# First norm's scale applied when the first products are read out, the start's loads re-ordered, and the forget table built earlier and head by head

## What was changed

- Segment k=0 no longer works on normalised x. ScalarE rounds `h * gain` into `x_hi` and VectorE puts the remainder into `x_lo` while the tiles are still being transposed; the factor `rstd` is multiplied in by VectorE as each unit of `fox_in` is read out of PSUM (`normed_out`, and `gate_out` for the gates, whose sigmoid ScalarE then takes in place). The gain comes from one small transpose at the start. `norm_sum` runs behind unit 0.
- The weights of unit 0 are split in two halves (`start_hi`, `start_lo`), so that the first four k-tiles can be used ahead of the others. x is loaded in two halves of its columns, behind only the identity table and the meta tokens; the other tables are loaded through GpSimd's queue once unit 0's weights are there.
- The forget logits use `h` and weights that GpSimd has multiplied by the gain; they stand behind unit 1 with the transposes of the vector tables. Their negation and cumulative sums are done within the last pair of units of segment k=0.
- GpSimd fills `c_diag` with 16 instructions of 272 columns, one per head, instead of one of 4,352. `small_done` is gone; `head_sums` waits on `vec_ready` 4. VectorE no longer waits for `c_diag`, and its small columns and memsets are done earlier.

The diff, cut to its core:

```diff
         def _(sp):
-            sp.dma_start(const_f[:], dram["const_f"]).then_inc(x_landed, 16)
+            sp.dma_start(const_f[:, 0:P], dram["const_f"][:, 0:P]).then_inc(x_landed, 16)
             sp.dma_start(x_tok[0:META, 0, :], dram["meta_tokens"]).then_inc(x_landed, 16)
-            sp.dma_start(x_tok[:, 1:3, :], dram["x"].rearrange("b (s p) d -> p (b s) d", p=P)).then_inc(x_landed, 16)
+            for n, landed in ((0, x_landed), (1, x_second_landed)):
+                half = slice(n * (D // 2), (n + 1) * (D // 2))
+                sp.dma_start(x_tok[:, 1:3, half], dram["x"].rearrange("b (s p) d -> p (b s) d", p=P)[:, :, half]).then_inc(landed, 16)
...
# ScalarE
-            split_hi(0, 0, UNIT)
+            def first_tiles_hi(g):
+                act.wait_ge(h_ready, 2 * g + 2)
+                for k in range(2 * g, 2 * g + 2):
+                    ins = nc.scalar.activation(x_hi[:, k, :], h[:, k, :], ACT.Copy, scale=first_gain[:, k:k + 1])
+                ins.then_inc(x_hi_ready, 1)
+
+            act.wait_ge(gain_ready, 1)
+            for g in range(3):
+                first_tiles_hi(g)
+            act.wait_ge(raw_landed[0], 16)
+            nc.scalar.activation(w_hi[0][:, 0:UNIT // 2], raw[0][:, 0:UNIT // 2], ACT.Copy).then_inc(start_hi, 1)
+            first_tiles_hi(3)
+            nc.scalar.activation(w_hi[0][:, UNIT // 2:UNIT], raw[0][:, UNIT // 2:UNIT], ACT.Copy).then_inc(hi_ready, 1)
             split_hi(0, 1, UNIT)
             act.wait_ge(const_set, 1)
             for g in range(4):
-                act.wait_ge(h_ready, 2 * g + 2)
                 nc.scalar.activation(sq[:, 2 * g:2 * g + 2, :], h[:, 2 * g:2 * g + 2], ACT.Square).then_inc(norm_sq, 1)
             inverse_rms(0, L)
-            for g in range(4):
-                act.wait_ge(x_scaled, g + 1)
-                nc.scalar.activation(x_hi[:, 2 * g:2 * g + 2, :], xn[:, 2 * g:2 * g + 2, :], ACT.Copy).then_inc(x_hi_ready, 1)
...
-            gemm("fox_in", gates1, k=2)
+            gemm("fox_in", fox_gates, k=2)
...
# VectorE
+            def first_tile_lo(k):
+                dve.wait_ge(x_hi_ready, k // 2 + 1)
+                ins = V.scalar_tensor_tensor(out=x_lo[:, k, :], in0=h[:, k, :], scalar=first_gain[:, k:k + 1], in1=x_hi[:, k, :].bitcast(F32),
+                                             op0=ALU.mult, op1=ALU.subtract)
+                if k % 2:
+                    ins.then_inc(x_lo_ready, 1)
+
             for k in range(KD):
                 dve.wait_ge(h_turned, k + 1)
                 V.tensor_copy(h[:, k, :], ps[:, k, 0:L]).then_inc(h_ready, 1)
+                if k == 2:
+                    dve.wait_ge(h_ready, 2)
+                if k >= 2:
+                    first_tile_lo(k - 2)
+            dve.wait_ge(start_hi, 1)
+            V.tensor_tensor(w_lo[0][:, 0:UNIT // 2], raw[0][:, 0:UNIT // 2], w_hi[0][:, 0:UNIT // 2].bitcast(F32), ALU.subtract).then_inc(start_lo, 1)
+            dve.wait_ge(h_ready, KD)
+            first_tile_lo(KD - 2)
+            first_tile_lo(KD - 1)
+            dve.wait_ge(hi_ready, 1)
+            V.tensor_tensor(w_lo[0][:, UNIT // 2:UNIT], raw[0][:, UNIT // 2:UNIT], w_hi[0][:, UNIT // 2:UNIT].bitcast(F32), ALU.subtract).then_inc(lo_ready, 1)
+            split_lo(0, 1, UNIT)
...
-            gemm("fox_in", copy_out(lambda it, s: proj1[:, bass.ds(it * 4 + 2 * s, 2), :], L), k=0, ada="fox_in")
+            qk_normed_out = normed_out(lambda it, s: proj1[:, bass.ds(it * 4 + 2 * s, 2), :])
+
+            def queries_and_keys(it, s, pair):
+                last = type(it) is int and it == 3
+                if last and s == 1:
+                    forget_negated()
+                qk_normed_out(it, s, pair)
+                if last and s == 2:
+                    forget_sums()
+
+            gemm("fox_in", queries_and_keys, k=0, ada="fox_in", unroll_last=True)
...
-            V.tensor_scalar(subln, vec("da_subln_2"), 1.0 - LAMBDA_INIT, None, ALU.mult).then_inc(small_done, 1)
...
-            dve.wait_ge(c_ready_fox, 1)
...
# GpSimd
-            pool.dma_start(masks_f, dram["const_masks"].rearrange("p (a b) -> p a b", b=P)).then_inc(const_landed, 16)
+            pool.wait_ge(raw_landed[0], 16)
+            pool.dma_start(const_f[:, P:], dram["const_f"][:, P:]).then_inc(ones_landed, 16)
...
+            G.tensor_tensor(w_f, w_f, first_gain.unsqueeze(2).to_broadcast([P, KD, F_ROWS]), ALU.mult).then_inc(w_f_scaled, 1)
...
-            G.tensor_tensor(c_diag[:, 0:FOX_HEADS * L].rearrange("p (a b) -> p a b", b=L), f_tmp[:, 1:2, :].to_broadcast([P, FOX_HEADS, L]),
-                            pick.unsqueeze(2).to_broadcast([P, FOX_HEADS, L]), ALU.mult).then_inc(c_ready_fox, 1)
+            for h1 in range(FOX_HEADS):
+                ins = G.tensor_tensor(c_diag[:, h1 * L:(h1 + 1) * L], f_tmp[:, 1, :], pick[:, h1:h1 + 1].to_broadcast([P, L]), ALU.mult)
+            ins.then_inc(c_ready_fox, 1)
...
# TensorE
             def head_sums(it, s):
                 g = it * 2 + s
                 pe.wait_ge(hq_sq, g + 1)
-                pe.wait_ge(small_done, 1)
+                pe.wait_ge(vec_ready, 4)
                 pe.wait_ge(f_neg, 1)
...
-            gemm("fox_in", from_norm(0), xh, xl, L, k=0, late=forget_logits, ada="fox_in", sums=(2, 4))
-            pe.wait_ge(more_landed, 16 * 5)
-            for r in range(1, 4):
-                turn_vectors(r)
+            gemm("fox_in", from_first, xh, xl, L, k=0, late=first_norm_sum, after=forget_logits, ada="fox_in", sums=(2, 4), halves=True)
```

More of the change, by code:

```diff
@@ L76, in constants @@
     strict = np.where(i[None, :] < i[:, None], 0.0, -1e30)
-    resets = np.ones((P, L))
-    resets[:, ::P] = 0.0
     own_row = i[:, None] % 32 == np.arange(FOX_HEADS)[None]
     pick = np.where(own_row, np.array([-1.0, -1.0, 1.0, -1.0])[i // 32][:, None], 0.0)
-    f = np.concatenate([eye, np.ones((P, P)), block_ones, causal, causal.T, resets, pick], axis=1).astype(np.float32)
+    f = np.concatenate([eye, np.ones((P, P)), block_ones, causal, causal.T, pick], axis=1).astype(np.float32)
     slopes = 2.0 ** (-8.0 * (np.arange(4) + 1) / 4)
@@ L319, in vecs @@
             return cols[:, 0, VEC[name] + a:VEC[name] + a + n]
-        more_landed, small_done, lam_read, c_split = (
-            sem(n) for n in ("more_landed", "small_done", "lam_read", "c_split"))
+        more_landed, lam_read, c_split = (
+            sem(n) for n in ("more_landed", "lam_read", "c_split"))
         x_landed, const_landed, vec_landed, mix_landed = sem("x_landed"), sem("const_landed"), sem("vec_landed"), sem("mix_landed")
+        x_second_landed, gain_landed, ones_landed = (sem(n) for n in ("x_second_landed", "gain_landed", "ones_landed"))
+        gain_turned, gain_ready, w_f_scaled, start_hi, start_lo = (sem(n) for n in ("gain_turned", "gain_ready", "w_f_scaled", "start_hi", "start_lo"))
         raw_landed = [sem(f"raw_landed{s}") for s in range(2)]
@@ L422, in split_hi, with gemm @@
                 nc.scalar.activation(w_hi[s][:, 0:size], raw[s][:, 0:size], ACT.Copy).then_inc(hi_ready, 1)
-            def gemm(name, evac=None, k=None, per=0, late=False, defer=False):
+            def gemm(name, evac=None, k=None, per=0, late=False, defer=False, unroll_last=False):
                 g = GEMMS[name]
@@ L431, in gemm @@
                     last = at + 2 * pairs == g["first"] + g["units"]
-                    peel = last and (defer or at + 2 * pairs >= N_UNITS or UNIT_SIZE[at + 2 * pairs] != g["size"])
+                    peel = unroll_last or last and (defer or at + 2 * pairs >= N_UNITS or UNIT_SIZE[at + 2 * pairs] != g["size"])
                     def body(it, size, ahead=False, defer=False):
@@ L540, in _, with forget_logs, fox_gates @@
             for g in range(4):
-                act.wait_ge(h_ready, 2 * g + 2)
                 nc.scalar.activation(sq[:, 2 * g:2 * g + 2, :], h[:, 2 * g:2 * g + 2], ACT.Square).then_inc(norm_sq, 1)
             inverse_rms(0, L)
-            for g in range(4):
-                act.wait_ge(x_scaled, g + 1)
-                nc.scalar.activation(x_hi[:, 2 * g:2 * g + 2, :], xn[:, 2 * g:2 * g + 2, :], ACT.Copy).then_inc(x_hi_ready, 1)
             act.wait_ge(vec_ready, 1)
             nc.scalar.activation(c_silu, vecs("c_2", 0, KD), ACT.Exp, scale=-1.0).then_inc(c_gate, 1)
[L549 to L556, removed]
-                    return
-                read_wait(pair, s)
-                nc.scalar.activation(proj1[:, bass.ds(it * 4 + (24 + 2 * s), 2), :], ps[:, 2 * s:2 * s + 2, 0:L],
-                                     ACT.Sigmoid).then_inc(banks_free[s], 1)
+            def forget_logs(it, s, pair):
+                if type(it) is not int or it != 3 or s < 2:
+                    return
+                act.wait_ge(f_neg, 1)
+                steps.done(nc.scalar.activation(f_tmp[0:F_ROWS, 2, :], f_tmp[0:F_ROWS, 1, :], ACT.Exp))
+                steps.wait()
```

(115 more changed lines are left out.)

22 lines of the change are left out of this document (11 added, 11 removed).

## What the kernel has to compute

```python
def fox_attention(h, norm_g, w_in, b_f, q_gain, k_gain, w_out):
    xn = rms_norm(h, norm_g)                    # x * rsqrt(mean(x*x) + eps) * gain
    q, k, v, f_logit, o_gate = split(xn @ w_in, [D, 2 * D, 3 * D, 3 * D + H])
    q = rms_norm(q.reshape(B, L, H, hd), q_gain) * (hd ** -0.5)
    k = rms_norm(k.reshape(B, L, H, hd), k_gain)
    log_f = log_sigmoid(f_logit + b_f)          # 16 heads, one value per token and head
    c = cumsum(log_f, axis=1)                   # along the tokens
    s = q @ k.T + c_t - c_s                     # per head, causal, then softmax
    o = softmax(s) @ v
    return (o * sigmoid(o_gate)) @ w_out
```

## Baseline

| | |
|---|---|
| median of 3 runs | 1510.44 us |
| profiled execution, its own time | 1507.81 us |
| its span | 1505.9 us |
| busy: PE (TensorE) | 1406.7 us, 93% |
| busy: DVE (VectorE) | 995.1 us, 66% |
| busy: ACT (ScalarE) | 600.8 us, 40% |
| busy: POOL (GpSimd) | 81.2 us, 5% |
| share of the chain that ended last, by engine | PE 79%, DVE 9%, ACT 5%, issue 5%, DMA 1% |
| first unit: ACT rounds 2,048 columns (L422) | 1.91 us |
| first unit: DVE takes the remainder (L960) | 2.29 us |
| first tiles: DVE copies one tile of 272 columns to h (L1164) | 0.44 us |
| 48 matmuls of a unit in segment k=1 on the chain (L1922) | 6.05 us |
| granted clock of PE, 40 to 83 us / 83 to 101 us / 101 to 140 us | 1.00 / 0.82 / 0.95 |

### Profiler output for the unedited kernel

One profiled execution on the slowest core, in us unless ns is written; L12 is line 12 of the kernel. 1 busy time (PEld: TensorE's weight loads), 2 busy tenths in 40 slices (PEclk: granted clock), 3 DMA queues, 4 the chain that ended last, 5 costly groups with the idle time before them and its releaser, 6 DMA issues.

```text
span 1505.9 us, 29490 instructions
## 1 busy us (share of the span) xinstructions
PE 1406.7 (93%) x11888; PEld 1358.6 (90%) x11888; DVE 995.1 (66%) x1293; ACT 600.8 (40%) x590; POOL 81.2 (5%) x107
## 2 busy tenths in 40 slices
PE   5979998999999989899999899999899988899997
PEld 4968888999999989799999899998898878899997
DVE  4574455678765776578876688776686345796654
ACT  3234222543434424454443443433334454544432
POOL 2020000000000100000000011100020000000000
PEclk9989989999999999999999999999899999999998
DMA  5633103456685542355577488897383343375672
GB/s 168 196 112 112 57 29 118 142 180 196 195 229 166 172 132 95 125 171 180 195 207 211 141 272 272 268 255 216 128 282 123 105 137 109 133 253 180 188 192 66
DMA packets 263065, 252.47 MB, mean 168 GB/s; under 512 B 4681, under 2 KB 250572, under 8 KB 262996
## 3 DMA queue, kind: packets, MB, share of 16 engines
q1 hardware_dynamic: 251808, 212.37, 45.7%
q0 software_dynamic: 10992, 39.06, 7.6%
q10 hardware_dynamic: 196, 0.06, 0.0%
HBM read 250.42 MB, written 1.05 MB: 167 GB/s over the span
## 4 chain that ended last, share of the span: by engine, by line
PE 79%; DVE 9%; ACT 5%; issue 5%; DMA 1%; SPq 0%; DVEq 0%; ACTq 0%
PE ps L1922 65%; ACT w_hi L422 3%; DVE w_lo L960 3%; PE ps L1998 2%; PE ps L1946 2%; PE ps L2147 1%; DMA raw<-in_fox_w_in 1%; PE ps L2082 1%; DVE proj L980 1%; PE ps L2364 1%; PE ps L2132 1%; PE ps L2044 1%; PE ps L2126 1%; PE ps L2077 1%; DMA raw<-in_ffn_w_down 1%
## 5 line engine op out<-in xcount | busy, mean ns | idle before, releaser
L1922 PE MATMUL ps<-x_hi,w_hi 128*128 128x272 f32 (+2 forms) x2208 | 639.9, 290 | 12.7 <-DVE x_lo L1137 4.5
L1922 PE MATMUL ps<-x_hi,w_lo 128*128 128x272 f32 (+2 forms) x2208 | 630.9, 286 | 0.0
L1922 PE MATMUL ps<-x_lo,w_hi 128*128 128x272 f32 (+2 forms) x2208 | 630.6, 286 | 0.0
L960 DVE TENSOR_TENSOR w_lo<-raw,w_hi 128x2048 fp32r<-128x2048 f32 (+1 forms) x185 | 451.3, 2440 | 191.5 <-ACT w_hi L422 190.7
L422 ACT ACTIVATE w_hi<-raw 128x2048 fp32r<-128x2048 f32 (+1 forms) x185 | 374.4, 2024 | 413.8 <-PE ps L1922 380.9
L1922 PEld LDWEIGHTS ps<-x_hi,w_hi 128*128 128x128 f32 x2208 | 419.2, 190 | 19.9 <-issue 17.4
L1922 PEld LDWEIGHTS ps<-x_lo,w_hi 128*128 128x128 f32 x2208 | 419.4, 190 | 0.4
L1922 PEld LDWEIGHTS ps<-x_hi,w_lo 128*128 128x128 f32 x2208 | 419.3, 190 | 0.0
L1922 PE MATMUL ps<-g_hi,w_hi 128*128 128x256 f32 (+2 forms) x768 | 219.2, 285 | 8.6 <-DVE w_lo L960 3.2
L1922 PE MATMUL ps<-g_hi,w_lo 128*128 128x256 f32 (+2 forms) x768 | 217.8, 284 | 0.0
L1922 PE MATMUL ps<-g_lo,w_hi 128*128 128x256 f32 (+2 forms) x768 | 217.3, 283 | 0.0
(11 more groups left out here) (319 smaller groups left out, 1316.5 us busy)
## 6 DMA issues: line engine op xcount, KB each, us to landing
raw<-in_ffn_w_gate SPq DMA_DIRECT2D x44, 1024.0 KB, 5.2
raw<-in_ffn_w_up SPq DMA_DIRECT2D x44, 1024.0 KB, 5.2
raw<-in_ffn_w_down SPq DMA_DIRECT2D x32, 1408.0 KB, 6.9
v_tok<-in_w_ada POOLq DMA_DIRECT2D x72, 512.0 KB, 4.3
raw<-in_w_in SPq DMA_DIRECT2D x20, 1024.0 KB, 5.2
raw<-in_fox_w_in SPq DMA_DIRECT2D x16, 1024.0 KB, 5.6
raw<-in_hgrn_w_in SPq DMA_DIRECT2D x16, 1024.0 KB, 5.4
raw<-in_fox_w_out SPq DMA_DIRECT2D x4, 1024.0 KB, 5.0
```

Of the source, the lines that this page charges most:

```text
L960: V.tensor_tensor(w_lo[s][:, 0:size], raw[s][:, 0:size], w_hi[s][:, 0:size].bitcast(F32), ALU.subtract).then_inc(lo_ready, 1)
L1922: ins = T_.matmul(dst, w[:, kt, m * P:(m + 1) * P], x[:, kt, 0:T], start=(kt == 0 and i == 0), stop=(kt == kts - 1 and i == 2))
```

## On the chip

The edit saved 1.4% of the run time.

The changed kernel takes 1490.84 us (median of 4 runs, 1488.04 to 1492.91) against 1512.35 us for the kernel before (4 runs, 1510.19 to 1514.42). The ratio is 0.9857, 95% interval 0.9831 to 0.9883: 21.5 us less, with 17.7 to 25.6 us inside the interval. The forecast was 1489 us, which took 21.5 us off the 1510.44 us known then.

A forecast was written before the change was run, and what follows sets the result against it. TensorE was taken to bound the kernel (93% busy, 79% of the chain of waits). Savings of 10.5 us at the start, 10.5 in the forget chain and 0.5 in segment k=2 made 21.5 us: 1489 us, range 1483 to 1496.

The forecast's parts named there:

- The forget chain: TensorE's 10.31 us gap before the first head sums: sixteen short GpSimd instructions and earlier sums leave 1 to 2 us; about 10.5 us saved.
- The slow first head sums: Head sums behind that gap: the slow clock, 3.96 us instead of 1.83, goes too, counted within the 10.5 us.
- The start: From kernel start to unit 2: unit 2, near 46.7 us before, starts at 36, some 10.5 us earlier.
- The mis-sized term: Unit 0 at the start: begins near 15.3 us, held by its second half until about 17.5, ends near 22.
- The segment of the gates: Segment k=2: perhaps 0.5 us saved, as ScalarE rounds ahead of the gates.
- The strongest way to the other side: Norm sum waits for late ones table, VectorE held by each of sixteen; gaps move, 3.8 us added: 1513 us; slower 0.01.

## Review

### Why the prediction came out right, and which of its terms did not

The main cause of the gain is that the two long gaps of TensorE at the head of the kernel were closed, and everything behind them is bound by TensorE and simply moved forward. In the two traces 8.6 us came from the start and 11.2 us from the stretch between the first segment of the first product and its last; all other stretches together gave -0.4 us. The spans differ by 19.5 us, the medians by 21.5 us (ratio 0.9857, 0.9831 to 0.9883, which is 17.7 to 25.6 us), and the forecast was 21.5 us in two terms of 10.5 and one of 0.5. That the two agree to a tenth is luck: one term came out 1.9 us too large, one 0.7 too small, and a loss of 5.0 us was not foreseen.

**The forget chain was forecast at 10.5 us and gave 11.2 us.** It put the gap down to one instruction of GpSimd holding VectorE, and expected short instructions and earlier sums to close it. The cause of the gap was right: TensorE stood idle for 10.31 us because the column it needed was set behind an addition of 128x4 elements that took 7.14 us while one GpSimd instruction ran for 7.44 us. With nothing but that instruction split into 16 in the kernel before, the addition took 0.33 us and the gap 3.51 us. The Trainium skill ("SBUF — State Buffer", Terms) describes the port pair that VectorE and GpSimd share as exclusive and held for the full instruction, the loser blocked. The traces agree: every run with the single instruction shows VectorE's first addition behind its start held for 6.85 to 7.14 us of its 7.44 to 7.45, and the five runs with 16 show 0.19 to 0.33 us.

Which part of the change closed the gap was not told rightly. The prediction named the splitting and the earlier sums; it did not name the largest part, that TensorE no longer waits for a column set behind the held addition. From the end of unit 8, the first of the values, to the start of unit 12, the first of the gates, TensorE needed:

| kernel | us | saved |
|---|---|---|
| before | 38.0 | |
| before, table split by heads | 34.6 | 3.4 |
| before, small columns ahead of the addition | 31.6 | 6.4 |
| changed, but the table in one instruction | 28.1 | 9.9 |
| changed | 26.8 | 11.2 |

The three units with their four groups of head sums take 25.5 us by themselves (3 x 6.05 and 4 x 1.83), so the changed kernel leaves 1.3 us. Taking the awaited columns from behind the held addition gave 6.4 us by itself. That together with the earlier sums and VectorE's other small work done earlier gave 9.9 us with the hold of 7.00 us still in place; the splitting added the last 1.3 us. So the size of this term is partly luck. In timed runs, splitting alone gave 0.23% (ratio 0.9977, 0.9965 to 0.9989) and the small columns alone 0.57% (0.9943, 0.9918 to 0.9967). The slow first head sums, 3.96 us instead of 2.07, went with the gap, as forecast.

**The start was forecast at 10.5 us and gave 8.6 us.** It was to come from products that no longer wait for the norm, its sum behind the first unit, and earlier loads; all three came. With the sum of squares put back ahead of the first unit, the second pair of units started at 41.03 us instead of 38.08, since TensorE then began 3.1 us later. The other 5.7 us, from 46.7 to 41.03, are nearly all the factor applied behind the products. The sum began at 19.05 us in both, but now the first unit follows it at once, where the kernel before had rstd, scaling and rounding in between, 5.0 us on its chain. With the old order of loads and the rest as changed, the second pair started at 41.11 us; these 3.0 us overlap with the others. The split of the first unit's weights in halves was not run alone; by the trace it let that unit start up to 2.0 us sooner (the remainders of the two halves ended at 15.85 and 17.81 us), an estimate.

The mis-sized term was the first unit. It was to start at 15.3 us and end at 22, with a wait for the second half of its weights in between. It started at 15.95 and ended at 24.20, the weights were there in time, and 18 of its matmuls came every 0.226 us instead of every 0.126, which costs 1.8 us. That could be read from the kernel before, whose first unit had matmuls 0.226 us apart from 29.8 to 32.8 us at a granted clock of 0.50. The Trainium skill ("TensorE: Matmul & The Clock Gate", Part 1) has TensorE at 1.2 GHz after idling and at 2.4 GHz once busy; the trace of before agrees: 0.50 from 29.8 to 32.8 us, behind a wait of 3.6 us, and 1.00 from 40 to 83 us, where it does not pause.

The profiled execution of before was also a quick one at the start. x landed at 8.00 us in it, and unit 2 started at 46.7 us; in the traces of the kernel before with one edit each, both behind the start, x landed at 9.18 and 10.67 us and unit 2 started at 49.2 and 49.5. With the new order of loads x landed at 6.29 to 6.96 us in four traces, and unit 2 started at 38.1 to 38.4 in the three of them with the sum behind unit 0. Against those others the start gains about 11 us. This may be why the medians differ by 2 us more than the two spans, but single traces do not show it, as the same code behind the first attention differs by up to 6.0 us between them.

**The segment of the gates was forecast at +0.5 us; 0.6 us came, and then 5.0 were lost.** The forecast was that ScalarE would round the next weights sooner, and it did (0.02 us behind the unit instead of 0.64, as it no longer reads the gates out). The table of stages has 2.1 us for this stretch, but the other 1.5 us are TensorE's clock: the kernel before ran at a granted clock of 0.69 from 141 to 152 us, the changed one at 0.83 from 120 to 130. From VectorE's copy of the values to the row maximum of pair 5 the one needed 36.4 us and the other 34.9, but four variants of the changed kernel, with the same order there up to that point, needed 33.3 to 36.5. What the prediction did not see is that the read-out of the last gate unit moved to VectorE, in order behind the row maximum of pair 6, and that the scores of pair 7 need its banks. Moved ahead of the row maximum of pair 5, it let those scores follow at once, and the stretch, from the row maximum of pair 5 to the first attention scores, fell from 21.3 to 18.5 us; the whole time did not change by more than its noise (1491.75 us against 1490.84). The rest of the loss is the clock in it: 0.54 over the stretch in the changed kernel, 0.78 before, and 0.83 in the variant with the table in one instruction, which has the same order there and took 17.7 us. What makes the clock fall sooner in one run than in the other stays open.

The strongest way to the other side, that the gaps would only move, did not come about. The ones table was there before the sum of squares needed it (the sum followed unit 0 without a wait, 24.20 us), and VectorE's instructions beside the 16 short ones were stretched by 0.4 us or less each.

### What to carry to other kernels

Where an engine waits for a small result, look at what stands ahead of that result in its producer's queue: moving the awaited instruction up gave 6.4 us here, almost twice what shortening the hold gave (3.4 us), and left the 7 us hold in place. A normalisation factor that is the same for a whole column of the product can be applied as the result is read out, which takes the chain of sum, root and scaling off the start. When a read-out moves from one engine to another, follow the banks it frees: the new owner's queue may put it behind work it has nothing to do with.

### What the runs showed of the hardware that was not expected

- The 16 short GpSimd instructions are slower than the one they replace even where VectorE has little to do beside them: 9.67 us against 7.44 for the same 4,352 columns, and 15.93 us in the changed kernel, where VectorE works beside them. The view by tile gives their duration as minimum, median and maximum, first and last start:

```profile
L1900 POOL TENSOR_TENSOR c_diag<-scratch,const_f_sb x16: 632/636/2685, 82.0 to 97.2; 128x272 fp32r<-128x272 f32 x16
```

  The longest of them, 2.69 us, starts at 92.95 us beside a weight remainder of VectorE (92.59 to 95.13 us, 2.54 us long instead of 2.29). So GpSimd is held as well, and cutting its work into short instructions does not shorten what VectorE's long ones cost it.
- The slow matmuls at the start move to whatever comes first. With the sum of squares first, it took 5.72 us instead of 3.67, and units 0 and 1 took 12.09 us together; in the changed kernel unit 0 comes first, and the two took 14.30 us (8.26 + 6.04). The three together are the same within 0.2 us.
- x landed between 8.00 and 10.67 us in four traces with the old order of loads (8.00, 9.18, 9.62, 10.67). A later landing does not always cost its length: with the new order, x landed at 6.29 us in one trace and at 6.96 in another, and unit 2 started at 38.08 and 38.12 us, because the first unit took 8.26 us in the one and 7.62 in the other.
- The same code, from the projection behind the first attention to the end, took 1268.6 to 1274.6 us in eight traces: four within 1268.6 to 1269.9, four within 1273.2 to 1274.6. The runs do not show why.
